# Expert sums of a mixed attention and PEER layer: TensorE takes chunks in pairs

### Which function is being tuned?

```python
hid = jax.nn.gelu(jnp.einsum('chkd,cd->chk', u[ids], x_c), approximate=False)
return jnp.einsum('chk,chkd->cd', (gate * hid).astype(v.dtype), v[ids])
```

### Which lines change?

TensorE waits for two chunks, then goes through the six banks and adds both chunks' products (six in a row) into each bank. `v_done` is raised by two at the end of a pair. The split values have four slots. The programs of the other engines are as before, but for the number of slots.

```diff
-    VSLOT, WSLOT = 4, 3
+    VSLOT, WSLOT = 4, 4
...
-            for c in range(NCHUNK):
-                b = c % WSLOT
-                pe.wait_ge(v_lo, c + 1)
-                pe.wait_ge(w_lo, c + 1)
+            for c in range(0, NCHUNK, 2):
+                pe.wait_ge(v_lo, c + 2)
+                pe.wait_ge(w_lo, c + 2)
                 for o in range(NB):
                     i, h = slice(o // 2 * P, o // 2 * P + P), slice(o % 2 * 512, o % 2 * 512 + 512)
-                    mm = matmul3(nc, o_ps[:, o], (wh[:, b, i], wl[:, b, i]), (vh[:, b, h], vl[:, b, h]),
-                                 c == 0, c == NCHUNK - 1)
-                    if c == NCHUNK - 1:
+                    for b in (c % WSLOT, c % WSLOT + 1):
+                        mm = matmul3(nc, o_ps[:, o], (wh[:, b, i], wl[:, b, i]), (vh[:, b, h], vl[:, b, h]),
+                                     c + b % 2 == 0, c + b % 2 == NCHUNK - 1)
+                    if c == NCHUNK - 2:
                         mm.then_inc(o_done, 1)
-                if c < NCHUNK - 1:
-                    mm.then_inc(v_done, 1)
+                if c < NCHUNK - 2:
+                    mm.then_inc(v_done, 2)
```

### What does the profiler show before the change?

How to read it: one execution, slowest core, us unless ns; L and a number is a source line. 1 busy time by engine, 2 the same in 40 slices (tenths; PEclk the granted TensorE clock), 3 DMA queues, 4 the chain that set the end, 5 groups by cost and what they waited for, 6 DMA issues and landing times. The chain is left out here.

```text
span 2335.6 us, 37118 instructions
## 1 busy us (share of the span) xinstructions
PE 2063.2 (88%) x14305; PEld 1796.5 (77%) x14305; DVE 1482.7 (63%) x3044; ACT 759.8 (33%) x1171; POOL 346.6 (15%) x307
## 2 busy tenths in 40 slices
PE   7999779967777898899999999777864999999999
PEld 6999757636766644899999999677763788888887
DVE  3222334354344342579999999777762788888887
ACT  3222242232111301333333343355541333333332
POOL 0000112000000000022222333000001233333331
PEclk9999956557677799899999999799986999999999
DMA  3222100001000122377777787217458999999997
GB/s 120 90 90 90 41 1 1 1 27 38 3 3 3 38 108 77 136 262 264 263 262 292 298 313 277 75 62 219 139 143 253 392 373 367 370 371 371 376 373 277
DMA packets 191901, 423.96 MB, mean 182 GB/s; under 512 B 16896, under 2 KB 116480, under 8 KB 190720
## 3 DMA queue, kind: packets, MB, share of 16 engines
q1 hardware_dynamic: 105344, 262.38, 31.1%
q0 software_dynamic: 36864, 134.23, 15.6%
q10 hardware_dynamic: 49536, 25.17, 3.9%
HBM read 367.16 MB, written 54.53 MB: 181 GB/s over the span
## 5 line engine op out<-in xcount | busy, mean ns | idle before, releaser
L80 PE MATMUL eo_ps<-vh,e_wh 128*128 128x512 f32 x768 | 300.6, 391 | 18.5 <-DVE e_wl L1848 18.5
L82 PE MATMUL eo_ps<-vl,e_wh 128*128 128x512 f32 x768 | 300.0, 391 | 0.0
L81 PE MATMUL eo_ps<-vh,e_wl 128*128 128x512 f32 x768 | 300.0, 391 | 0.0
L80 PE MATMUL h_ps<-x2h,q_uh 128*128 128x384 f32 x832 | 281.5, 338 | 4.5 <-DVE q_ul L1303 2.9
L81 PE MATMUL h_ps<-x2h,q_ul 128*128 128x384 f32 x832 | 280.3, 337 | 0.0
L82 PE MATMUL h_ps<-x2l,q_uh 128*128 128x384 f32 x832 | 280.2, 337 | 0.0
L1455 POOL DMA_INDIRECT q_urows<-in_u_rows,gidx x112 | 136.4, 1218 | 892.2 <-DVE gidx L1549 737.8
L1785 ACT CAST vh<-vraw 128x1024 fp32r<-128x1024 f32 x128 | 134.9, 1054 | 343.8 <-PE eo_ps L82 309.8
L80 PE MATMUL ps_z<-xh,wh 128*128 128x264 f32 x688 | 196.6, 286 | 5.7 <-DVE xl L211 5.7
L1805 POOL DMA_INDIRECT e_rows<-in_v,gidx x128 | 156.4, 1222 | 300.6 <-DVE e_acc_t L1826 275.4
L81 PE MATMUL ps_z<-xh,wl 128*128 128x264 f32 x688 | 195.7, 284 | 0.0
(11 more groups left out here) (299 smaller groups left out, 4124.3 us busy)
## 6 DMA issues: line engine op xcount, KB each, us to landing
vraw<-in_v SPq DMA_DIRECT2D x128, 512.0 KB
h_uraw<-in_u SPq DMA_DIRECT2D x104, 512.0 KB
G_scratch<-g_stage ACTq DMA_DIRECT2D x24, 1024.0 KB, 5.5
gm<-G_scratch SPq DMA_DIRECT2D x128, 192.0 KB
e_hid<-HID_scratch SPq DMA_DIRECT2D x128, 192.0 KB
wraw<-in_w_z SPq DMA_DIRECT2D x43, 512.0 KB
HID_scratch<-q_hid SPq DMA_DIRECT2D x104, 192.0 KB
g_uraw<-in_u SPq DMA_DIRECT2D x24, 512.0 KB, 4.0
```

Source lines behind the costliest of these rows:

```text
L80: nc.tensor.matmul(out, a[0], b[0], start=start, stop=False)
L81: nc.tensor.matmul(out, a[1], b[0], start=False, stop=False)
L82: return nc.tensor.matmul(out, a[0], b[1], start=False, stop=stop)
```

### How fast was the old version?

| what | value |
|---|---|
| median of 3 runs | 2332.43 us (2323.91 to 2335.66) |
| the profiled execution's own time | 2337.38 us |
| its span in the trace | 2335.6 us |
| TensorE matmul busy | 2063.2 us (88%) |
| VectorE busy | 1482.7 us (63%) |
| ScalarE busy | 759.8 us (33%) |
| first and last start of a matmul of the expert sums | 1800.9 and 2331.4 us |
| matmuls of the expert sums | 2304, mean 391 ns each in the records (they overlap) |

### What happened to the run time?

The edit cost 8.2% of the run time.

| | before | after |
|---|---|---|
| median | 2329.52 us (2297.84 to 2346.08, 10 runs) | 2511.13 us (2486.77 to 2522.29, 10 runs) |
| ratio after to before, 95% interval | | 1.0818 (1.0762 to 1.0874) |
| the profiled execution's own time / span | 2337.38 / 2335.6 us | 2497.29 / 2495.5 us |
| first to last start of a product of the expert sums | 1800.9 to 2331.4, 530.5 us | 1775.8 to 2491.3, 715.5 us |

The kernel became 181.6 us slower by the medians, and the expert sums alone became 185.0 us longer in the two traces. The spans differ by only 159.9 us, because the profiled execution of after came to this stage 25 us earlier.

A forecast was written before the change was run, and what follows sets the result against it. The prediction took TensorE to set the pace in the expert sums and added 149 us of stalls at pairs and 4 us for a later first pair: 2332 + 149 + 4 = 2485 us, range 2462 to 2550.

The forecast's parts named there:

- TensorE is the bound before: In the settled expert sums, TensorE was said to set the pace, busy for 50.00 of 50 us at full clock.
- six products per bank in a row save nothing: In the expert sums, products stay the same, with starts about 0.227 us apart whether or not the bank changes.
- the fourth slot doesn't help: In ScalarE's program, splitting V still needs the slot that the previous pair gives back only at its very end.
- VectorE's work for two chunks, 7.2 us, stays hidden behind 8.16 us of products: In the expert sums, VectorE's other work for a pair, about 7.2 us, was to hide behind 8.16 us of products.
- 62 gaps are left, of 2.4 us each, 149 us: At pair boundaries, TensorE stalls for 2.31 us plus a hand-off of about 0.1, 62 times: 149 us.
- the first pair starts later, 2 to 4 us: At the start of the expert sums, the first pair begins a chunk's preparation later, some 2 to 4 us.
- the sum can leave out the clock: For TensorE after pair gaps, the forecast sum held no lower clock; a drop at every gap would add about 75 us.
- gaps of half a microsecond: In the gate matrix, short TensorE gaps that kept the clock at 1.00, used to judge the clock after pair gaps.
- one stall of 4.6 us: Early in the expert sums, a stall of several microseconds followed by a clock of 0.60, used to judge the clock.
- 149 + 4 us on top of 2332: The forecast sum: 149 us for stalls at pairs and 4 us for the first pair's later start, giving 2485 us.
- the 2560 us that the prediction itself gave if the clock fell at every gap: Whole kernel's time if every 2.4 us gap dropped TensorE's clock for some 2.5 us, adding about 75 us.

### Why was the prediction right, and where a term was short?

The main cause of the measured outcome, 181.6 us more by the medians, is an order of two statements that pairs bring onto the critical path. ScalarE casts V of the next chunk before the weights of the present one. When TensorE hands slots back only at the end of a pair of chunks, that V cast waits for the previous pair's end, and the weights for which the next pair waits stand behind it. With only these two statements exchanged, pairs and all else kept, the expert sums took 550.1 us, where the change as given took 715.5 us and the kernel before 530.5 us. The whole kernel's median was then 2339.46 us in place of 2511.13 us (ratio to before 0.9973, 0.9901 to 1.0044).

- **That TensorE is the bound before, so that any gap of its own is lost time:** right. It was busy for 50.00 of 50 us before, and for 38.57 to 40.86 us after.
- **That six products per bank in a row save nothing:** right. With six slots in place of four, pairs ran without gaps at 223 products in 50 us, where the kernel before had 222, and the time was 1.0073 of before (0.9977 to 1.0170).
- **That the fourth slot doesn't help:** right. With pairs and four slots, the V cast of the next chunk still waits for the previous pair's end; with single chunks, four slots in place of three gave 0.9955 of before (0.9894 to 1.0016).
- **That VectorE's work for two chunks, 7.2 us, stays hidden behind 8.16 us of products:** right for the change as given, where VectorE itself waited 5.71 us for the high weights at the boundary looked at. With the two casts exchanged it was not quite hidden: 17 waits of about 0.7 us stayed.
- **That 62 gaps are left, of 2.4 us each, 149 us:** the count was right, the size a little short. A gap adds 2.57 us to a pair (10.73 us in place of 8.16), 159 us in all: 2.29 us from the boundary to the end of the low weights (2.31 us in the trace of before, as the prediction read it), 0.15 us until the first product starts, and some 0.13 us because the first products after a pause start a little further apart (0.31 us from the first to the second, and 0.23 further on).
- **That the first pair starts later, 2 to 4 us (an estimate without a row):** this didn't show. The stage's start loses 8.5 us before and 8.4 us after.
- **That the sum can leave out the clock:** this step was wrong. The prediction saw the risk and gave 75 us, 1.2 us for each gap, if every gap were followed by the lower clock, but put nothing of it into its sum. In fact 16 of the 61 gaps of 2.29 us were followed by a stretch at 1.2 GHz, each costing 1.61 us: 26 us. With small products filling all but 0.50 us of each gap, none was, and the expert sums became 24.0 us shorter though the chain was as long.

For the clock the prediction went by gaps of half a microsecond and one stall of 4.6 us. The trace of before has nearer rows, which it didn't use: while the gate matrix is made, TensorE pauses 19 times for 2.30 to 2.32 us, mostly 10.3 us apart. One such pause, and two windows with one each:

```profile
1655.26 1.16 PE L1680 MATMUL g_ps<-g_hot 128*128 128x128 f32 x8 [2.31 <-DVE g_hot L1662]
```

```profile
1680.00:1690.00 10.00, 7.68 (x56) 7.36 (x55) 7.43 (x21) 5.15 (x7) 0.00 (x0) 1.00 0.95 274
1690.00:1700.00 10.00, 7.69 (x50) 7.37 (x49) 7.26 (x21) 4.89 (x6) 0.00 (x0) 0.90 0.95 272
```

Through the first 16 of these pauses the clock stayed at 1.00; in the windows of the last three it was 0.90, 0.84 and 0.83. So the rows before already said that a gap of this length is followed by the lower clock at times, and neither never nor always.

The forecast was 149 + 4 us on top of 2332; the trace has 159 + 26 us. The forecast median was 2485 us, and 2511 us were measured. That lies inside the stated range, 2462 to 2550 us, which had room for part of the clock's price, though not for the 2560 us that the prediction itself gave if the clock fell at every gap.

### What carries over to other kernels?

When a consumer takes its input in larger groups, look at each producer's program for a step that waits for the group before and stands in front of a step that the group now waiting needs. With one chunk at a time such an order was hidden by a chunk in hand; in pairs it cost 2.57 us 62 times. One more pair of slots removed the settled gaps, and an exchange of two statements removed all but 19.6 of 185.0 us. Price the gap twice: once as lost time, and once as a possible fall of TensorE's clock behind it, and for the second look in the trace for gaps of the same length in other stages.

### What did the runs show of the hardware that wasn't expected?

- Gaps of one and the same length had two outcomes: of the 61 gaps of TensorE of 2.29 us, 45 left the next pair's time as it was, and 16 were followed by a stretch at 1.2 GHz, at every third or fourth pair. The regularity is seen and not explained. Gaps of 0.50 us (filled) were never followed by one in the settled part, nor were the 17 gaps of 0.6 to 1.0 us in the kernel with the two casts exchanged.
- Work that is of no use made the stage shorter: 504 filling products (1008 records) shortened it by 24.0 us.
- The mean clock between 200 and 800 us, a stage that no kernel here changes, was 0.69 in the trace of before and 0.73 to 0.80 in the others, and 25 executions of the kernel before ran from 2286.20 to 2343.16 us. Such a spread hides changes of a few microseconds; lengths of the stage itself repeat better (530.5 and 532.1 us for two kernels with the same products in the same order).
